# A four-layer gated trunk on eight cores: the dilated attention's third pattern scored for 1024 queries at once, one score task at a time, and weight slots released in halves

## The chip, the cores and the metric

The kernel runs on the 8 cores of one Trainium2 chip. Each core computes one batch element and none talks to another. The metric is the device time of the slowest core in microseconds. PE is TensorE, ACT is ScalarE, DVE is VectorE, POOL is GpSimd, SP is the engine whose queue issues most transfers.

## What is computed

Four layers with one final RMSNorm, per core on x of 2048 x 1024:

```python
h = rmsnorm(x, g_norm[l]);  proj = h @ w_in[l]          # 1024 x 9216
a_u, a_v, a_gate, q, k, v, b_gate, gate_logits = split(proj)
y_a = spatial_gating(gelu(a_u), gelu(a_v), ...) * silu(a_gate)
y_b = dilated_attention(q, k, v) * silu(b_gate)          # 16 heads of 64
x = x + (sigmoid(g_a) * (y_a @ w_proj_a) + sigmoid(g_b) * (y_b @ w_proj_b)) @ w_out
```

The attention sums three patterns (window, dilation) = (128,1), (512,4), (2048,16), each over blocks of 128 keys, with an ALiBi penalty and a causal mask, and divides by the common softmax sum. In the third pattern the keys are split into 16 residues of 128 keys each, and every query meets the 128 keys of its own residue.

## The kernel before

Each layer runs through these stages on PE: the rows of V (`v_rows`), the projections of Q and K for the first pair of heads, the attention with the projections of the next pair folded in, the gate of branch B (`bg`), the merge of B, branch A, its merge, and the output projection (`out_rows`). The change touches the first three.

**Weights.** They come in chunks of 1024 x 256 through four slots (`NSLOT`, `m.W`), read by POOL's queue in the order of use. `acquire()` waits for the next chunk, `release(n)` notes that PE has come far enough for the oldest n slots to be overwritten. POOL waits for that before it issues the load of the chunk four places later (line 1000).

**V.** `v_rows(l, n0, n1)` makes 32 groups of 16 matmuls of 256 columns. Group n works on half of the columns of V (two chunks) and on 128 rows of the sequence, by `v_group(n)`: four groups of one half, then four of the other, through the sequence. All four chunks are acquired at n = 0 and released in twos at n = 27 and n = 31. A group of four rows needs the normalised input HT of its quarter of the sequence, for which PE waits at n = 0, 8, 16, 24. DVE makes HT in `norm` (line 764). Each group's result goes by way of a staging tile to DRAM (`vd`), from where the attention reads it back with other strides.

**Attention.** It goes over 8 pairs of heads hp, and for each over four blocks b of 512 queries, so over n = 4 hp + b from 0 to 31. For each n there are five tasks of scores: four of kind s12 (two pieces of the first or second pattern, at b > 0 eight matmuls of 128 columns, fewer at b = 0) and one of kind s3 (the third pattern for 512 queries: 16 residues x 2 heads, 32 matmuls of 32 columns). A task's scores fill two PSUM banks (pair 0/1 or pair 2/3, in turns), one ACT instruction of 128 x 1024 makes the exponentials into one of four tiles PT (`weights_of`), one DVE instruction multiplies them by the mask (`mask`), and PE multiplies them with V into the outputs (`values`), which lie in banks 5 to 7. Once the last values of an n are in, ACT takes a logarithm of each head's sum and one exponential (`normalise`, two of 64 x 512 and one of 128 x 512), and DVE scales the outputs. Between the tasks PE does the Q and K projections of the next pair of heads, in halves of four matmuls of 512 columns (`qk_half`), all in bank 4, which DVE empties with a cast (lines 814 and 817). For hp = 7 there are none of these.

The order is written out by hand for each engine (loops at lines 370, 631, 853). For one n, PE does: scores 0; half of Q; values 2 of n-1; scores 1; values 3 and 4 of n-1; the other half of Q; scores 2 and 3; K; scores 4; values 0 and 1. ACT does: weights 0, masks, weights 1, normalise of n-1, weights 2, 3, 4. Both run strictly in this order.

**V read back.** For each hp SP loads VL0, VL2 and VL1 (768 KB each, lines 1022, 1034, 1028), in this order. VL0 has two buffers, VL1 and VL2 one each, so VL2 of hp is issued when the last third-pattern values of hp-1 are done, and VL1 when the last second-pattern values are.

Of the kernel before, what the change touches and what calls it, by code (L numbers as in the profile page):

```python
# [22 lines left out]
class Mem:  # L23


    def __init__(self, nc):
# [18 lines left out]
        self.WSM = self.new([8, 128], BF16)  # L45
        self.BSR = self.new([1024], BF16)
# [10 lines left out]
        self.DD = self.at(t + 8192, [512], F32)  # L57
        self.MK = [self.at(t + 10240 + i * 2560, [2, 2, 256], BF16) for i in range(2)]
        self.MK3 = [self.at(t + 10240 + i * 2560 + 2048, [2, 128], BF16) for i in range(2)]
# [27 lines left out]
def task(n, i):  # L87

    hp, b = n // 4, n % 4
    kind = "s3" if i == (0 if b == 3 else 2) else "s12"  # L90
    a = ((0, 4, 6, 0, 2) if b == 3 else (0, 2, 0, 4, 6))[i]
    return hp, kind, b, a


def v_group(n):

    return n // 4 % 2, n // 8 * 4 + n % 4
# [61 lines left out]
def tensor_program(eng, m, ps, sem, v, n_chunks):  # L159
# [52 lines left out]
    def v_rows(l, n0, n1):  # L212

        for n in range(n0, n1):
            half, i = v_group(n)
            if n == 0:
                v_weights[:] = [acquire() for _ in range(4)]
            if n % 8 == 0:
                eng.wait_ge(sem["ht"], (l * 4 + n // 8 + 1) * 8)
# [7 lines left out]
            if n in (27, 31):  # L227
                release(2)
# [25 lines left out]
    for l in range(NL):  # L254
# [3 lines left out]
        def qk(hp, w, s, bank):  # L258
# [3 lines left out]
            if hp % 2 == 1 and w == 1 and s == 3:  # L262
                release(2)
# [3 lines left out]

        def scores(n, i):

            if n >= 32:  # L270
                return
            hp, kind, b, a = task(n, i)
            t = 5 * n + i
            bank = 2 * (t % 2)
            if i == 0 or kind == "s3":

                for w, s in [(0, b), (1, b)] if kind == "s12" else [(1, s) for s in range(4)]:
                    k = ("qk", l, hp, w, s)
                    eng.wait_ge(sem["evac"][v.bank[k]], v.evac[k])
            begin(("s", l, t), bank, bank + 1)  # L280
            qt, kt = m.QT[hp % 2], m.KT[hp % 2]

            def both(cols, k, pat, u):
                for hh in range(2):
                    r = slice(hh * 64, hh * 64 + 64)
                    q = queries_of(qt[r, 512 * b:512 * (b + 1)], pat, u)
                    out = ps[bank + hh][:, cols]
                    if pat < 2:
                        out = out.rearrange("p (a m) -> p a m", a=(16, 4)[pat])
                    ins = mm(out, kt[r, k], q, True, True)  # L290
                return ins

            if kind == "s12":
                for u in range(2):
                    pat, nq, kprev, kcur, _, _ = pieces(b)[a + u]
                    if kprev is not None:
                        both(slice(u * 256, u * 256 + 128), kprev, pat, nq)
                    ins = both(slice(u * 256 + 128, u * 256 + 256), kcur, pat, nq)
            else:
                for r in range(16):  # L300
                    ins = both(slice(r * 32, (r + 1) * 32), slice(r, S, 16), 2, r)
            end(("s", l, t), ins)

        opened = set()

        def values(n, i):
            if not 0 <= n < 32:
                return
            hp, kind, b, a = task(n, i)
            t = 5 * n + i  # L310
            if b == 0:

                if kind == "s3":
                    eng.wait_ge(sem["vl2"], 16 * (l * 8 + hp + 1))
                elif a == 0:
                    eng.wait_ge(sem["vl0"][hp % 2], 16 * (l * 4 + hp // 2 + 1))
                elif a == 4:
                    eng.wait_ge(sem["vl1"], 16 * (l * 8 + hp + 1))
# [202 lines left out]
def scalar_program(eng, m, ps, ps2, sem, v):  # L521
# [65 lines left out]
    for l in range(NL):  # L587
# [26 lines left out]
        def normalise(n):  # L614
            if n < 0:
                return
# [527 lines left out]
```

## Time and profile before

| | |
|---|---|
| median of 3 runs | 3785.77 us (3782.17 to 3786.29) |
| the profiled execution | 3783.69 us |
| its span, slowest core | 3782.2 us (cores 3762.4 to 3782.2) |
| PE busy | 3547.2 us, 94% |
| DVE / ACT busy | 1713.8 us, 45% / 1670.3 us, 44% |

The rows below are of core 7, the slowest. Times inside the trace count from the start of its span. A bracket at a row's end gives the idle time of the engine before it and what ended it. PEclk is the granted TensorE clock: 1.00 is 2.4 GHz, 0.50 is 1.2 GHz. In a row of windows each busy time is followed by its count of instructions in parentheses.

### The profile page before, as it was taken

The numbers are of one execution on the slowest core, as the hardware profiler recorded it, in microseconds if no ns is written. First come the engines' busy times: TensorE is split into PE (matmuls) and PEld (weight loads), VectorE is DVE, ScalarE is ACT, GpSimd is POOL, SyncE is SP. The second block draws the span as 40 slices with busy tenths as digits, with TensorE's granted clock in tenths as the row PEclk, the third lists the DMA queues.
The fourth block names the chain that finished last, engine by engine and source line by source line (L and its number), as shares of the span: only waits on it lengthen the run. The fifth ranks groups of instructions, "written<-read, shape, count | busy, mean of one in ns | idle before, by whom it ended". The sixth has DMA issues, their size and how long they took to land.

```text
span 3782.2 us, 80678 instructions; the slowest of 8 cores (3762.4 to 3782.2 us)
## 1 busy us (share of the span) xinstructions
PE 3547.2 (94%) x31168; PEld 2072.3 (55%) x31168; DVE 1713.8 (45%) x2713; ACT 1670.3 (44%) x2573; POOL 184.3 (5%) x216
## 2 busy tenths in 40 slices
PE   5889899999989989999989998999999998999997
PEld 4656545544556654644465665474446666456444
DVE  3365522543546642354345663244343666224435
ACT  3377723421247752432225774152122777325213
POOL 0000000000000000000100000000010000000000
PEclk8999899999999989999999998999999998999999
DMA  5543322323462322222444332222254242223224
GB/s 133 107 79 83 66 34 34 40 29 48 80 122 63 88 48 38 35 37 31 57 98 85 88 71 50 39 35 34 34 67 123 63 99 55 45 34 40 29 39 118
DMA packets 443456, 236.36 MB, mean 62 GB/s; under 512 B 204624, under 2 KB 438352, under 8 KB 443088
## 3 DMA queue, kind: packets, MB, share of 16 engines
q0 software_dynamic: 216448, 109.07, 22.6%
q1 hardware_dynamic: 226640, 122.13, 11.5%
q8 instruction: 261, 4.28, 0.5%
q14 instruction: 107, 0.88, 0.1%
HBM read 306.68 MB, written 33.55 MB: 90 GB/s over the span
## 4 chain that ended last, share of the span: by engine, by line
PE 87%; DMA 8%; DVE 2%; issue 1%; ACT 1%; POOL 0%; SPq 0%; DVEq 0%; ACTq 0%; POOLq 0%
PE ps L178 86%; DMA arena<-vd 5%; DMA arena<-w_in 2%; ACT arena L523 1%; DVE arena L764 1%; DVE arena L814 1%; PE ps L237 0%; PE ps L517 0%; DVE arena L739 0%; DMA arena<-x 0%; PE ps L417 0%; POOL arena L1000 0%; DVE arena L788 0%; DVE arena L917 0%; SPq L1005 0%
## 5 line engine op out<-in xcount | busy, mean ns | idle before, releaser
L178 PE MATMUL ps<-arena 128*128 128x512 bf16 (+5 forms) x30880 | 3502.5, 278 | 180.5 <-DMA arena<-vd 69.5
L178 PEld LDWEIGHTS ps<-arena 128*128 128x128 bf16 (+1 forms) x30880 | 2033.2, 108 | 1647.7 <-issue 382.7
L523 ACT ACTIVATE arena<-ps 128x512 bf16<-128x512 f32 (+3 forms) x1760 | 1295.9, 750 | 1838.6 <-PE ps L178 1785.0
L739 DVE TENSOR_TENSOR arena<-ps,arena 128x512 bf16<-128x512 f32 (+3 forms) x800 | 529.3, 673 | 942.1 <-PE ps L178 863.4
L739 DVE TENSOR_TENSOR arena<-arena 128x1024 bf16<-128x1024 bf16 (+2 forms) x1028 | 625.0, 621 | 418.7 <-ACT arena L523 397.7
L523 ACT ACTIVATE arena<-arena 128x512 f32<-128x512 f32 (+4 forms) x528 | 262.5, 531 | 152.0 <-DVE arena L739 126.7
L1000 POOL DMA_DIRECT2D arena<-w_in x144 | 126.2, 879 | 2342.2 <-PE ps L178 2237.7
L814 DVE CAST arena<-ps 128x512 bf16<-128x512 f32 x128 | 88.5, 691 | 328.2 <-PE ps L178 328.2
L917 DVE SCALAR_TENSOR_TENSOR arena<-arena,ps 128x512 bf16<-128x512 bf16 x128 | 87.8, 686 | 67.4 <-ACT arena L523 67.4
L817 DVE CAST arena<-ps 128x512 bf16<-128x512 f32 x128 | 88.5, 691 | 59.4 <-PE ps L178 56.2
L764 DVE SCALAR_TENSOR_TENSOR arena<-arena 128x512 bf16<-128x512 f32 (+1 forms) x160 | 107.5, 744 | 13.7 <-ACT arena L523 13.7
L782 DVE CAST arena<-ps 128x512 bf16<-128x512 f32 x64 | 43.8, 689 | 136.3 <-PE ps L178 136.3
L922 DVE SCALAR_TENSOR_TENSOR arena<-arena 128x512 bf16<-128x512 bf16 x128 | 88.5, 692 | 13.7 <-DVE arena L917 0.5
L682 ACT ACTIVATE arena<-arena 128x512 bf16<-128x512 f32 x128 | 80.7, 631 | 12.0 <-ACT arena L523 0.4
L523 ACT ACT_TABLE_LOAD x29 | 37.2, 1283 | 100.1 <-DVE arena L748 32.0
L237 PE MATMUL ps<-arena 128*128 128x128 f32 x128 | 24.2, 348 | 31.5 <-DMA arena<-x 17.1
L1000 POOL DMA_DIRECT2D arena<-w_o x32 | 28.0, 876 | 300.0 <-PE ps L178 300.0
L237 PEld LDWEIGHTS ps<-arena 128*128 128x128 f32 x128 | 19.1, 180 | 36.2 <-issue 35.8
L1000 POOL DMA_DIRECT2D arena<-w_pb x16 | 14.0, 873 | 480.4 <-PE ps L178 480.4
L1000 POOL DMA_DIRECT2D arena<-w_pa x16 | 14.0, 874 | 404.0 <-PE ps L178 404.0
L908 DVE TENSOR_SCALAR arena<-arena 128x1024 bf16<-128x1024 bf16 x64 | 25.7, 480 | 8.3 <-ACT arena L523 8.3
L748 DVE TENSOR_SCALAR arena<-ps 128x512 f32<-128x512 f32 x20 | 13.8, 692 | 30.5 <-PE ps L178 30.5
(16 smaller groups left out, 99.3 us busy)
## 6 DMA issues: line engine op xcount, KB each, us to landing
arena<-w_in POOLq DMA_DIRECT2D x144, 512.0 KB, 7.3
arena<-vd SPq DMA_DIRECT2D x96, 768.0 KB, 11.0
vd<-arena SPq DMA_DIRECT2D x128, 192.0 KB, 1.9
arena<-w_o POOLq DMA_DIRECT2D x32, 512.0 KB, 5.8
arena<-x SPq DMA_DIRECT2D x16, 512.0 KB, 14.5
arena<-w_pb POOLq DMA_DIRECT2D x16, 512.0 KB, 5.6
arena<-w_pa POOLq DMA_DIRECT2D x16, 512.0 KB, 5.7
out<-arena SPq DMA_DIRECT2D x16, 512.0 KB, 5.9
```

Source lines behind the costliest of these rows:

```text
L178: return eng.matmul(out, lhsT=lhsT, rhs=rhs, start=start, stop=stop, skip_group_check=True)
L237: ins = eng.transpose(ps[half][:, c4 * 128:(c4 + 1) * 128], m.XS[i % 8][:, ct * 128:(ct + 1) * 128], m.IDT)
L523: return eng.activation(out=out, in_=in_, func=func, scale=scale)
L682: eng.activation(out=m.JUNK, in_=gg, func=AF.Square, scale=1.0, accum_out=m.SSQ[:, hb, i:i + 1]).then_inc(sem["ssq"], 1)
L739: return eng.tensor_tensor(out=out, in0=a, in1=b, op=op)
L764: eng.scalar_tensor_tensor(out=out, in0=x, scalar=g, in1=m.RSTD[s], op0=ALU.mult, op1=ALU.mult).then_inc(sem["ht"], 1)
L782: eng.tensor_copy(out=m.VST[n % 6].rearrange("p a (h c) -> p a h c", h=3)[:, :, 0:3:2, :], in_=ps[bank][:, :].rearrange("p (a h c) -> p a ...
L814: eng.tensor_copy(out=m.QT[hp % 2][:, s * 512:(s + 1) * 512].rearrange("p (r m) -> p r m", r=16), in_=ps[bank].rearrange("p (m r) -> p r m ...
L817: eng.tensor_copy(out=m.KT[hp % 2][:, s * 512:(s + 1) * 512], in_=ps[bank]).then_inc(sem["evac"][bank], 1)
L917: eng.scalar_tensor_tensor(out=sg, in0=sg, scalar=1.0, in1=ps[bank][:, :], op0=ALU.add, op1=ALU.mult).then_inc(sem["evac"][bank], 1)
L922: eng.scalar_tensor_tensor(out=uu, in0=uu, scalar=0.5, in1=sg, op0=ALU.mult, op1=ALU.mult).then_inc(sem["ug"], 1)
L1000: eng.dma_start(out=m.W[i % NSLOT], in_=w.rearrange("(kt p) f -> p kt f", p=128)).then_inc(sem["w"][i % NSLOT], 16)
```

## The change

**Third pattern.** Its scores are taken once for every two n (an even n and the next), for 1024 queries, in two tasks of 8 residues: `scores3(n, 0)` and `scores3(n, 1)`, each with 16 matmuls of 64 columns and the same strided keys as stationary operand. Both write banks 2 and 3. They have their own tiles PT3, and their exponentials and masks (`weights_of3`, `mask3`) are as large as before. The values of the third pattern, `values3(n)`, stay as they were, 32 matmuls of 32 columns for each n. So there are ten score tasks for two n, as before.

**Order.** The loops go over two n at a time. Each n now has four s12 tasks, and (for the odd and the even n alike) no two of them are adjacent; in the even n `scores(n, 1)` and `scores3(n, 1)` are. The second pattern comes first for b = 3 and last otherwise. The tile PT of task i is reused by task i of the next n.

**Slots.** `v_group` takes the first 8 groups from half 0, 4 from half 1, 8 from half 0, 12 from half 1. The chunks of half 0 are acquired at n = 0 and released at n = 19, those of half 1 acquired at n = 8 and released at n = 31. PE's wait for HT now stands before the groups of half 0 with i = 0, 4, 8, 12, so at n = 0, 4, 12, 16. The two Q and K chunks of a pair hp = 2j, 2j+1 are no longer released at their last use, but after `values3(n)` at b = 0 of the odd hp. The bias row of branch A is loaded by POOL before chunk 18 of the layer instead of chunk 4.

```diff
 def v_group(n):
-    return n // 4 % 2, n // 8 * 4 + n % 4
+    if n < 8:
+        return 0, n
+    if n < 12:
+        return 1, n - 8
+    if n < 20:
+        return 0, n - 4
+    return 1, n - 16
...
-            if n == 0:
-                v_weights[:] = [acquire() for _ in range(4)]
-            if n % 8 == 0:
-                eng.wait_ge(sem["ht"], (l * 4 + n // 8 + 1) * 8)
+            if n in (0, 8):
+                v_weights[2 * half:2 * half + 2] = [acquire(), acquire()]
+            if half == 0 and i % 4 == 0:
+                eng.wait_ge(sem["ht"], (l * 4 + i // 4 + 1) * 8)
...
-            if n in (27, 31):
+            if n in (19, 31):
                 release(2)
...
+        def scores3(n, half):
+            if n >= 32:
+                return
+            hp, b = n // 4, n % 4
+            bank = 2
+            if half == 0:
+                for w, s in ((0, b), (0, b + 1), (1, 0), (1, 1), (1, 2), (1, 3)):
+                    projected(hp, w, s)
+            begin(("t", l, n, half), bank, bank + 1)
+            q = m.QT[hp % 2][:, 512 * b:512 * (b + 2)].rearrange("p (c r m) -> p r c m", c=2, r=16)
+            for j in range(8):
+                r = 8 * half + j
+                ins = both(bank, slice(j * 64, j * 64 + 64), m.KT[hp % 2][:, r:S:16], q[:, r, :, :], 2)
+            end(("t", l, n, half), ins)
...
         def values3(n):
...
+            if b == 0 and hp % 2 == 1:
+                release(2)
...  (PE)
-        for n in range(33):
+        for n in range(0, 34, 2):
             scores(n, 0)
             qk_half(n, 0, 0)
             values(n - 1, 2)
-            scores(n, 1)
+            values3(n - 1)
+            scores3(n, 0)
             values(n - 1, 3)
-            values(n - 1, 4)
             qk_half(n, 0, 1)
-            scores(n, 2)
-            scores(n, 3)
+            scores(n, 1)
+            scores3(n, 1)
             qk_half(n, 1, 0)
             qk_half(n, 1, 1)
-            scores(n, 4)
-            if n < 32:
-                values(n, 0)
-                values(n, 1)
+            scores(n, 2)
+            values(n, 0)
+            scores(n, 3)
+            values(n, 1)
+            scores(n + 1, 0)
+            qk_half(n + 1, 0, 0)
+            values(n, 2)
+            values3(n)
+            values(n, 3)
+            qk_half(n + 1, 0, 1)
+            scores(n + 1, 1)
+            qk_half(n + 1, 1, 0)
+            qk_half(n + 1, 1, 1)
+            scores(n + 1, 2)
+            values(n + 1, 0)
+            scores(n + 1, 3)
+            values(n + 1, 1)
...  (ACT)
-        for n in range(33):
+        for n in range(0, 34, 2):
             weights_of(n, 0)
             masks(n)
+            normalise(n - 1)
+            weights_of3(n, 0)
             weights_of(n, 1)
-            normalise(n - 1)
+            weights_of3(n, 1)
             weights_of(n, 2)
             weights_of(n, 3)
-            weights_of(n, 4)
+            weights_of(n + 1, 0)
+            masks(n + 1)
+            normalise(n)
+            weights_of(n + 1, 1)
+            weights_of(n + 1, 2)
+            weights_of(n + 1, 3)
...  (DVE)
+            mask(n - 1, 2)
+            mask(n - 1, 3)
             mask(n, 0)
             next_qk(n, 0)
+            normalise(n - 1)
+            mask3(n, 0)
             mask(n, 1)
-            normalise(n - 1)
+            mask3(n, 1)
             next_qk(n, 1)
             mask(n, 2)
             mask(n, 3)
+            mask(n + 1, 0)
+            next_qk(n + 1, 0)
+            normalise(n)
+            mask(n + 1, 1)
+            next_qk(n + 1, 1)
...  (POOL)
-    bias_at = {52 * l + NSLOT: l for l in range(NL)}
+    bias_at = {52 * l + 18: l for l in range(NL)}
```

## Rows read from the trace of the kernel before

**Rows 1.** The page: busy time, and the chain that ended last by engine.

```profile
PE 3547.2 (94%) x31168; PEld 2072.3 (55%) x31168; DVE 1713.8 (45%) x2713; ACT 1670.3 (44%) x2573; POOL 184.3 (5%) x216
PE 87%; DMA 8%; DVE 2%; issue 1%; ACT 1%; POOL 0%; SPq 0%; DVEq 0%; ACTq 0%; POOLq 0%
```

**Rows 2.** Waits of PE: us in total, times, longest.

```profile
PE ps L178 <- DMA arena<-vd: 69.5, 32, 6.6
PE ps L178 <- DMA arena<-w_in: 53.2, 7, 10.1
PE ps L178 <- ACT arena L523: 32.5, 18, 2.6
PE ps L178 <- DVE arena L814: 10.4, 28, 0.4
```

**Rows 3.** Windows: us; busy PE, PEld, DVE, ACT, POOL; PEclk; DMA share; GB/s.

```profile
314.50:349.30 34.80, 34.43 (x559) 23.23 (x557) 24.00 (x37) 28.25 (x38) 0.74 (x1) 1.00 0.27 70
3176.80:3211.10 34.30, 22.24 (x440) 18.65 (x441) 17.35 (x27) 25.24 (x32) 0.33 (x1) 0.75 0.44 79
1343.70:1382.90 39.20, 25.12 (x453) 21.12 (x452) 18.02 (x28) 25.89 (x32) 0.99 (x2) 0.65 0.40 69
```

**Rows 4.** Groups by shape, PE: one s3 task in 248.30 to 249.31, two s12 from 266.70.

```profile
L178 PE MATMUL ps<-arena 64*128 64x32 bf16 x32 | 1.2, 211 | 0.0
...
L178 PE MATMUL ps<-arena 64*128 64x128 bf16 x8 | 0.4, 223 | 0.0
```

**Rows 5.** Groups by shape, whole trace: busy, mean ns of one, idle before.

```profile
L178 PE MATMUL ps<-arena 128*128 128x512 bf16 x10400 | 2334.4, 382 | 46.6 <-DMA arena<-w_in 32.4 <-DVE arena L814 10.4 <-DVE arena L739 2.7
L523 ACT ACTIVATE arena<-ps 128x1024 bf16<-128x1024 f32 x640 | 630.7, 1020 | 355.7 <-PE ps L178 355.5
L523 ACT ACTIVATE arena<-ps 64x512 f32<-64x512 f32 x256 | 151.6, 592 | 30.9 <-PE ps L178 26.0 <-issue 0.8
```

**Rows 6.** Timeline of ACT: weights and a normalise, then the next weights.

```profile
255.47 2.24 ACT L523 ACTIVATE arena<-ps 128x1024 bf16<-128x1024 f32 x3 [0.38 <-PE ps L178]
257.80 0.64 ACT L523 ACTIVATE arena<-arena 128x512 f32<-128x512 f32 x1
258.43 1.94 ACT L523 ACTIVATE arena<-ps 128x1024 bf16<-128x1024 f32 x2
```

**Rows 7.** Timeline of DVE, then of PE: bank 4 emptied at b = 3.

```profile
266.87 0.69 DVE L814 CAST arena<-ps 128x512 bf16<-128x512 f32 x1 [2.10 <-PE ps L178]
...
267.71 1.67 PE L178 MATMUL ps<-arena 128*128 128x512 bf16 x7 [0.37 <-DVE arena L814]
```

**Rows 8.** Timeline of PE at two changes of hp in layer 3.

```profile
2965.04 1.28 PE L178 MATMUL ps<-arena 128*128 128x32 bf16 x40 [1.27 <-DMA arena<-vd]
2967.45 21.68 PE L178 MATMUL ps<-arena 128*128 128x128 bf16 x340 [1.13 <-DMA arena<-vd]
...
3038.61 1.28 PE L178 MATMUL ps<-arena 128*128 128x32 bf16 x40 [1.34 <-DMA arena<-vd]
```

**Rows 9.** Windows: the granted clock around stalls of PE (columns as in Rows 3).

```profile
3030.00:3038.30 8.30, 7.27 (x94) 4.36 (x92) 6.16 (x10) 7.32 (x10) 0.00 (x0) 1.00 1.31 228
...
2966.70:2970.10 3.40, 2.65 (x12) 1.28 (x13) 0.00 (x0) 2.19 (x4) 0.00 (x0) 0.50 0.80 218
...
205.30:215.50 10.20, 7.11 (x96) 4.44 (x97) 2.58 (x4) 4.41 (x6) 0.00 (x0) 0.50 0.72 185
...
109.00:113.20 4.20, 2.43 (x23) 1.96 (x21) 3.79 (x6) 0.60 (x1) 0.00 (x0) 1.00 0.03 10
```

**Rows 10.** DMA issues around 2992.6, then around 2953: median us to landing.

```profile
arena<-vd SPq DMA_DIRECT2D x2, 768.0 KB, 5.8
...
arena<-vd SPq DMA_DIRECT2D x2, 768.0 KB, 10.9
arena<-w_in POOLq DMA_DIRECT2D x2, 512.0 KB, 7.8
```

**Rows 11.** Timeline of PE: the V rows and the first Q of layer 1.

```profile
999.96 61.48 PE L178 MATMUL ps<-arena 128*128 128x256 bf16 x528 [6.88 <-DMA arena<-w_in]
1068.42 45.40 PE L178 MATMUL ps<-arena 128*128 128x512 bf16 x540 [6.98 <-DMA arena<-w_in]
```

**Rows 12.** Windows: the clock after those two waits.

```profile
997.20:1004.00 6.80, 4.04 (x20) 2.81 (x21) 0.36 (x1) 0.00 (x0) 0.00 (x0) 0.50 0.35 46
1065.50:1072.30 6.80, 3.88 (x10) 1.43 (x11) 0.20 (x1) 0.00 (x0) 0.00 (x0) 0.50 1.29 181
```

**Rows 13.** Timeline of DVE, layers 0 and 1, then PE: the last quarter of HT.

```profile
106.20 5.39 DVE L764 SCALAR_TENSOR_TENSOR arena<-arena 128x512 bf16<-128x512 f32 x8 [1.82 <-ACT arena L523]
...
1022.05 5.38 DVE L764 SCALAR_TENSOR_TENSOR arena<-arena 128x512 bf16<-128x512 f32 x8
...
112.34 21.12 PE L178 MATMUL ps<-arena 128*128 128x256 bf16 x192 [1.77 <-DVE arena L782]
143.53 6.75 PE L178 MATMUL ps<-arena 128*128 128x512 bf16 x22 [10.07 <-DMA arena<-w_in]
```

More of the change, by code:

```diff
@@ L261, in qk, with both, projected @@
             project(("qk", l, hp, w, s), bank, qk_w[hp // 2][w], (hp % 2) * 128, s)
-            if hp % 2 == 1 and w == 1 and s == 3:
-                release(2)
         for ii in range(8):
             qk(0, ii % 2, ii // 2, ii)
+        def both(bank, cols, k, q, parts):
+            for hh in range(2):
+                r = slice(hh * 64, hh * 64 + 64)
+                out = ps[bank + hh][:, cols].rearrange("p (a m) -> p a m", a=parts)
+                ins = mm(out, k[r, :], q[r], True, True)
+            return ins
+        def projected(hp, w, s):
+            k = ("qk", l, hp, w, s)
+            eng.wait_ge(sem["evac"][v.bank[k]], v.evac[k])
         def scores(n, i):
@@ L271, in scores @@
                 return
[L272 to L302, printed above, removed]
@@ L304, in tensor_program @@
-        opened = set()
+            hp, b, a = task(n, i)
+            bank = 0 if n % 2 == 0 and i == 1 else 2 * (i % 2)
+            if i == 0:
+                projected(hp, 0, b)
+                projected(hp, 1, b)
+            begin(("s", l, n, i), bank, bank + 1)
+            kt = m.KT[hp % 2]
+            block = m.QT[hp % 2][:, 512 * b:512 * (b + 1)]
+            for u in range(2):
+                pat, nq, kprev, kcur, _, _ = pieces(b)[a + u]
+                q = queries_of(block, pat, nq)
+                if kprev is not None:
+                    both(bank, slice(u * 256, u * 256 + 128), kt[:, kprev], q, (16, 4)[pat])
+                ins = both(bank, slice(u * 256 + 128, u * 256 + 256), kt[:, kcur], q, (16, 4)[pat])
@@ new lines, in tensor_program, with product, open_outputs, out_bank @@
+        opened = set()
+        def product(n, hh, values, p, out):
+            key = ("o", l, n, hh)
+            first = key not in opened
+            opened.add(key)
+            return mm(out, values[:, 0:128] if hh == 0 else values[:, 64:192], p, first, False)
+        def open_outputs(n):
+            for hh in range(2):
+                if ("o", l, n, hh) not in opened:
+                    begin(("o", l, n, hh), 5 + (2 * n + hh) % 3)
+        def out_bank(n, hh):
+            return ps[5 + (2 * n + hh) % 3]
```

145 lines of the change are left out of this document (77 added, 68 removed).

## Prediction, made before the changed kernel ran

> **What bounds the kernel now.** I read the page first: PE is busy for 94% of the span and holds 87% of the chain that ended last, while ACT and DVE are under half busy [rows 1]. So the question is what PE waits for, and what work it has. The waits of PE come next [rows 2]: 69.5 us for V read back (`vd`), 53.2 us for weights (`w_in`), 32.5 us for ACT, 10.4 us for the cast that empties bank 4 (28 times 0.37, once per layer and pair of heads with projections, at b = 3). Then I looked at a pair of heads without a DMA wait by windows: in 34.8 us PE is busy for 34.43 and ACT for 28.25 [rows 3]. PE has no air there except the 0.37 us. ACT has 19% left, and that is little, because its order is fixed: an instruction that waits holds up all behind it. In hp 7, without projections, PE is busy for 22.2 of 34.3 us, ACT for 25.2: there the chain over ACT sets the pace, at a mean clock of 0.75.
>
> **Weights for V and Q.** PE waits 6.88 us at the first V rows of layer 1 and 6.98 us at its first Q [rows 11]; with their counterparts in the other layers and the 10.07 us in layer 0 [rows 13] these are the whole 53.2. Both go. The first V rows need only the two chunks of half 0, whose slots came free two output-row steps earlier. The first Q needs the slots released at n = 19 instead of 27, that is 12 groups of 1.75 us (21.12 us for 192 matmuls [rows 13]) before the end of V, 21 us, against 7 to 8 us from issue to landing. After each wait the clock was 0.50 while PE worked for 4.04 and 3.88 us [rows 12], which cost half of it: about 5 us at three V starts, 8 us at four Q starts. Against it stands layer 0: PE now needs the last quarter of HT at n = 16 instead of n = 24. DVE ends it at 106.20 + 5.39 = 111.6 us, and before, groups 16 to 19 (7.0 us) ran ahead of that, group 20 starting at 112.34 [rows 13]. Now group 20 starts at 111.7 + 7.0 = 118.7, 6.4 us later, and some 8 us of idle bring a slow clock, 2.5 us more. In the later layers HT's last quarter is ready in time: in layer 1 at 1022.05 + 5.38 = 1027.4 [rows 13], and group 16 would come some 6 us behind that, counted from group 2 at 14 groups of 1.75 us. Sum: -53.2 - 13 + 9 = **-57 us**.
>
> **V read back.** The long waits stand at the odd hp, where in the same microsecond two Q and K chunks are loaded: the `vd` transfers take 10.9 us to land then and 5.8 us without [rows 10]. The release after `values3` of the odd hp moves the chunks some 10 us behind them. At even hp PE didn't wait. Now VL1 is issued right behind VL2 (before, 2.1 us later), and PE wants VL1 about 9.5 us after the issue, so 5.8 us, or even 8, are in time. I take all 69.5 us as gained, plus 3 us lost to a late VL1 in layer 0, where loads and chunks start together. The clock fell at twelve such changes of pair: in layer 3 for 3.4 us with PE busy 2.65, in layer 0 for 10.2 us with PE busy 7.11 [rows 9]; half of that is 1.3 to 3.6 us each, 25 us in all. Sum: **-91.5 us**.
>
> **Wide scores.** An s3 task has 32 matmuls in 1.01 us, and 8 matmuls of 128 columns take 0.24 us [rows 4]: 31 ns each, at 32 and at 128 columns alike. So one of 64 columns costs the same 31 ns from both sides, and 32 of them per two n replace 64: -1.0 us. PE loses about 0.17 us where it enters and leaves a run of scores, and there are nine runs per two n instead of eight: -0.8 us. For the 14 pairs of n with projections in 4 layers: **-45 us** (-56 to -34). The exponentials and masks don't shrink: ten of 128 x 1024 for two n as before.
>
> **A new wait for ACT.** Both halves of the wide scores use banks 2 and 3. `scores3(n, 1)` must wait for the exponentials of `scores3(n, 0)`, which stand on ACT behind `normalise(n-1)`, and this waits for `values(n-1, 3)`, which PE does after `scores3(n, 0)`. From there ACT needs 258.43 - (255.47 + 1.02) = 1.94 us for the normalise [rows 6] and 1.02 for the exponentials [rows 5], and PE resumes 0.15 us after a bank is emptied (cast to 267.56, PE at 267.71 [rows 7]): 3.1 us. PE has half of Q (four of 2334.4/10400 = 0.224 us [rows 5], 0.95 with the change of shape) and `scores(n, 1)` (0.25). It stalls for 1.9 us. Behind it on PE wait K, the next scores and values; nothing else is late in that time. Thirteen even n per layer (n = 0 has no normalise; hp 7 below), 52 x 1.9 = **+98 us**. The bounds are 1.6 and 2.1 us.
>
> **The cast.** At b = 3 PE ran two score tasks after the end of Q and restarted at 267.71, 1.01 us after 266.70 [rows 4, 7], stalling for 0.37. In every odd n only one score task of 0.33 us stands there now: 0.68 us, 56 times, less the old 10.4: **+28 us**. In the even n the 1.9 us cover it.
>
> **The clock at the new wait.** The rows show both outcomes [rows 8, 9]: stalls of 1.27 and 1.13 us close together were followed by 3.4 us at 0.50; 1.34 us (1.03 of them inside the stretch of 8.3 us) left it at 1.00, and so did 1.77 us among dense 256-column matmuls in layer 0. The new 1.9 us stand next to dense Q and K matmuls, but also to narrow ones. I take a fall at 22 of the 52, at 1.5 us (half of 3.4 us, less what narrow work doesn't lose): **+33 us**, between 0 and 88.
>
> **Hp 7.** Four layers took 34.3 to 39.2 us [rows 3], about 36.4 in the mean, some 31 without the `vd` waits counted above. By the same steps as for the new wait, the changed order needs 8.5 us from one normalise to the next in the even n and 7.5 in the odd one, 16 for two n against 14.4 now. With a tail and a clock at 0.50 for half the time I get 37: 6 us more than 31, **+24 us** in four layers (+8 to +40).
>
> Sum: -57 - 91.5 - 45 + 98 + 28 + 33 + 24 = **-10 us**. The profiled execution took 3783.7 us, so 3773; the median of the runs lies 2 above it: **3775**.
>
> **The rivals.**
> *The clock holds.* If no 1.9 us stall brings it down, 33 us less: 3742. For it: 1.77 us left it at 1.00 [rows 9]. Against it: 1.27 and 1.13 us didn't. Chance 0.2. The Trainium skill (TensorE: Matmul & The Clock Gate, "Why this matters for your kernels") asks only that no gaps of more than about 3 us come between bursts of matmuls; by that rule this case would be the likeliest. The trace doesn't agree with it: the two shorter stalls of rows 8 were enough.
> *The clock falls at nearly every new wait* (the slower side). It decides from about 35 of the 52 on. At all of them, 1.7 us each, it is 55 us above the forecast: 3830. For it: near the new stall stand narrow score matmuls, like those beside the falls of rows 8. Against it: three quarters of a microsecond or more of dense work next to it. Chance 0.17.
> *V read back comes late.* VL2 and VL1 now leave together at all 28 changes of pair. If VL1 is 1 us late at each, with a slow clock at half of them (1.7 us), it is 28 + 24 = 52 us: 3827. For it: with weights in flight they took 10.9 us [rows 10]. Against it: 5.8 without, and 9.5 at hand. Chance 0.1.
> *The even spacing does what it says* and PE doesn't wait for ACT at `scores3(n, 1)`: 98 + 33 us less, 3644. It needs `normalise` out of the way, and ACT's order forbids that. Chance 0.06.
>
> **How the numbers follow.** The forecast has 0.47, with a range of its own from 3750 to 3805, by the bounds of the wait, the scores and hp 7. A measurement can tell about 0.2% (7.6 us) from no change, so faster ends at 3778.2 and slower begins at 3793.4. Faster: 0.2 + 0.06 + 0.22 of the forecast = 0.48. Slower: 0.17 + 0.1 + 0.08 = 0.35. Same: 0.17. The range from 3718 to 3835 leaves out the last rival and the far ends of the second and third.
>
> **What would show it.** PE's waits: `vd` and `w_in` near zero but for 8 us in layer 0, ACT at 52 x 1.9 + hp 7, above 110 us; the casts near 38 us. The s3 group has 2048 matmuls of 64 columns. A pair of heads with projections takes 38.0 us at full clock instead of 34.8. A window over an even n shows the idle time right before the second wide task. The prediction is wrong if that wait is under 1 us, if VL1 or VL2 is waited for at even hp, or if the clock is at 0.50 in most pairs.

## The result, and the profile after

The kernel after takes 3833.06 us (median of 8 runs, lowest 3823.31) against 3785.06 us for the kernel before in the same session: a ratio of 1.0121, interval 1.0106 to 1.0137. It is **1.2% slower**, 48 us. The forecast was 3775, 10 us faster than before, with a faster kernel as the likeliest outcome; the kernel moved the other way. The time lies in the range by 2 us, at its slow end. The profiled execution took 3824.91 us, its slowest core (core 2) has a span of 3823.3 us, and the eight cores lie between 3813.1 and 3823.3.

In some runs the cores of one die show a lower granted clock and take longer; the two medians above count these runs (without them they are about 3830 and 3784 us), the ratio and all medians and ratios below do not.

The page after, busy time and the chain by engine, which answer to [rows 1]:

```profile
PE 3493.9 (91%) x28714; PEld 2019.2 (53%) x29120; DVE 1732.5 (45%) x2713; ACT 1653.6 (43%) x2573; POOL 184.3 (5%) x216
PE 84%; ACT 5%; issue 4%; DVE 4%; DMA 3%; SPq 1%; ACTq 0%; DVEq 0%
```

From the trace of this core 406 records of 512-column matmuls are missing. Where one is missing PE looks idle, so its busy time is too low (core 5, whose trace is complete, has 3529.7 us), and "issue" and the waits ahead of 512-column matmuls are too high. DMA fell from 8% of the chain to 3%, ACT rose from 1% to 5%, DVE from 2% to 4%, and "issue" from 1% to 4% (3% on core 5). The waits of PE say it in us, with their times and the longest; they answer to [rows 2]. The first three rows are of core 2, the last two of core 5:

```profile
PE ps L188 <- ACT arena L571: 127.0, 71, 2.8
PE ps L188 <- DVE arena L801: 31.1, 28, 2.7
PE ps L188 <- DMA arena<-vd: 12.1, 8, 3.2
...
PE ps L188 <- DVE arena L876: 33.7, 56, 0.6
PE ps L188 <- issue: 11.2, 59, 0.3
```

Weights are gone from the list and `vd` fell from 69.5 to 12.1 (1.6 to 7.4 on the other cores); ACT went from 32.5 to 127.0 and the casts (L876) from 10.4 to 33.7, 56 of them. L801 is the line of the masks. New are 59 short pieces of "issue", 11.2 us in all; the complete traces of the kernel before have none. (Core 2 shows 38.8 us of casts and 29.8 us of "issue"; the difference is the missing records.)

The attention of layer 1 in the kernel after as a window (us; busy PE, PEld, DVE, ACT, POOL; PEclk; DMA share; GB/s), then the stages of all layers, measured from PE's first matmul of one to that of the next:

```profile
1083.50:1412.40 328.90, 267.03 (x3820) 175.21 (x3875) 190.91 (x279) 219.77 (x296) 7.00 (x8) 0.92 0.34 71
```

| stage, sum of its layers | before, us | after, us | change |
|---|---|---|---|
| V's first row to first Q (4) | 295.5 | 267.9 | -27.6 |
| first Q to first scores (4) | 63.6 | 54.8 | -8.8 |
| gate of B to the next V, with its wait (3) | 1597.2 | 1578.1 | -19.1 |
| attention (4) | 1205.5 | 1301.3 | +95.8 |

So outside attention the change gives 55 us (forecast: 57), and inside it costs 95.8, where the terms of the prediction add to +46.5. Of the miss by the profiled executions (3825 against 3773) 49 us lie in attention.

The timeline of PE after, 39 us at the full clock in layer 3, on core 1, whose trace is complete (start, busy span, instructions, and in brackets the idle time before), and the same stretch as a window:

```profile
2946.05 8.55 PE L188 MATMUL ps<-arena 64*128 64x64 bf16 x128 [1.99 <-ACT arena L571]
2955.19 6.14 PE L188 MATMUL ps<-arena 128*128 128x512 bf16 x90 [0.59 <-DVE arena L876]
2961.50 2.43 PE L188 MATMUL ps<-arena 64*128 64x64 bf16 x36 [0.17 <-issue]
2965.92 7.89 PE L188 MATMUL ps<-arena 64*128 64x64 bf16 x110 [1.99 <-ACT arena L571]
2974.42 6.22 PE L188 MATMUL ps<-arena 128*128 128x512 bf16 x92 [0.61 <-DVE arena L876]
2980.81 2.44 PE L188 MATMUL ps<-arena 64*128 64x64 bf16 x36 [0.17 <-issue]
2985.23 2.99 PE L188 MATMUL ps<-arena 64*128 64x64 bf16 x22 [1.99 <-ACT arena L571]
...
2946.05:2985.23 39.18, 33.58 (x493) 21.64 (x493) 24.61 (x37) 27.81 (x39) 1.75 (x2) 1.00 0.44 89
```

From one `scores3(n, 1)` to the next are 19.87 and 19.31 us: 39.2 us for a pair of heads, where 38.0 were predicted and 34.8 measured before [rows 3]. The two waits for ACT in it are 3.98 us and the two for the cast 1.20, so 34.0 us are left for PE's own work, against 34.43 before [rows 3]. It should have been 32.8. The timeline of ACT in the same stretch shows the reason of the long wait as predicted: the first half's exponentials (the x3 group begins with them) stand behind the normalise, and this behind PE.

```profile
2962.94 1.20 ACT L571 ACTIVATE arena<-ps 64x512 f32<-64x512 f32 x2 [2.52 <-PE ps L188]
...
2964.77 3.01 ACT L571 ACTIVATE arena<-ps 128x1024 bf16<-128x1024 f32 x3
```

Groups by shape of the kernel after, core 2 (busy us, mean ns of one, idle before):

```profile
L188 PE MATMUL ps<-arena 128*128 128x128 bf16 x4288 | 364.4, 227 | 38.3 <-DVE arena L801 26.0 <-DMA arena<-vd 12.1
...
L188 PE MATMUL ps<-arena 64*128 64x64 bf16 x2048 | 88.9, 228 | 137.6 <-ACT arena L571 124.1 <-issue 13.3
```

Before, the 64x32 scores (4096 of them) were busy for 149.9 us: the wide ones save 61 us of busy time, a little more than the 56 predicted. But the same 4288 value matmuls of 128x128, whose work did not change, went from 329.4 to 364.4 us at the same mean of one (228 and 227 ns). So they overlap less. In the new order each task of values stands alone between tasks of other shapes; that this is the reason is likely, but no run changes it alone. (A group's busy time also counts what overlaps other groups, so these differences don't simply add up to PE's time. The gaps of "issue" ahead of the wide scores, 13.3 us here, are 10.9 to 11.3 on the complete cores.)

### The profile page after: what moved, and what is told of

It is laid out like the page before. It is cut to its first block, busy times and chain, and to the rows that moved or that the text cites. A ratio compares the mean times of both kernels' runs of the same rounds, so it can differ in the third digit from the quotient of the medians.

```text
span 3823.3 us, 76109 instructions; the slowest of 8 cores (3813.1 to 3823.3 us)
## 1 busy us (share of the span) xinstructions
PE 3493.9 (91%) x28714; PEld 2019.2 (53%) x29120; DVE 1732.5 (45%) x2713; ACT 1653.6 (43%) x2573; POOL 184.3 (5%) x216
## 4 chain that ended last, share of the span: by engine, by line
PE 84%; ACT 5%; issue 4%; DVE 4%; DMA 3%; SPq 1%; ACTq 0%; DVEq 0%
PE ps L188 83%; ACT arena L571 5%; DMA arena<-vd 2%; DVE arena L826 1%; DVE arena L876 1%; DVE arena L801 1%; PE ps L247 1%; SPq L1109 1%; PE ps L565 0%; DMA vd<-arena 0%; DMA arena<-x 0%; PE ps L465 0%; DVE arena L850 0%; ACTq L575 0%; DVE arena L992 0%
## 5 line engine op out<-in xcount | busy, mean ns | idle before, releaser
L188 PE MATMUL ps<-arena 128*128 128x512 bf16 (+5 forms) x28426 | 3447.2, 283 | 275.3 <-ACT arena L571 127.0
L188 PEld LDWEIGHTS ps<-arena 128*128 128x128 bf16 (+1 forms) x28832 | 1979.0, 104 | 1741.8 <-issue 484.0
L801 DVE TENSOR_TENSOR arena<-ps,arena 128x512 bf16<-128x512 f32 (+3 forms) x800 | 529.4, 673 | 1020.2 <-PE ps L188 871.1
L801 DVE TENSOR_TENSOR arena<-arena 128x1024 bf16<-128x1024 bf16 (+2 forms) x1028 | 634.4, 623 | 453.6 <-ACT arena L571 427.8
L876 DVE CAST arena<-ps 128x512 bf16<-128x512 f32 x128 | 88.5, 691 | 255.3 <-PE ps L188 255.3
L879 DVE CAST arena<-ps 128x512 bf16<-128x512 f32 x128 | 88.4, 691 | 54.6 <-PE ps L188 52.0
L850 DVE COPY arena<-ps 128x512 f32<-128x512 f32 x16 | 11.0, 690 | 34.2 <-PE ps L247 34.2
```

The costliest lines, as they stand in the source:

```text
L188: return eng.matmul(out, lhsT=lhsT, rhs=rhs, start=start, stop=stop, skip_group_check=True)
L801: return eng.tensor_tensor(out=out, in0=a, in1=b, op=op)
L876: eng.tensor_copy(out=m.QT[hp % 2][:, s * 512:(s + 1) * 512].rearrange("p (r m) -> p r m", r=16), in_=ps[bank].rearrange("p (m r) -> p r m ...
L879: eng.tensor_copy(out=m.KT[hp % 2][:, s * 512:(s + 1) * 512], in_=ps[bank]).then_inc(sem["evac"][bank], 1)
```

## Experiments

### The slot part alone

The kernel before, with `v_group`, its acquires and its release at n = 19 as after; the release of the Q and K chunks, here behind `values(n, 4)`:

```diff
-            if hp % 2 == 1 and w == 1 and s == 3:
-                release(2)
...
+                if b == 0 and hp % 2 == 1:
+                    release(2)
```

> The kernel before with the slot part alone: the new order of the V groups, chunks acquired and released by halves, the Q and K chunks released after the third-pattern values at b = 0 of the odd hp. Scores, order and tiles as before. Theory: the w_in waits (53 us) and the vd waits at odd hp (69.5 us in all, less what stays at layer starts) go, with about 38 us of slow clock behind them, against 9 us more in layer 0: 3785 - 140 = 3645 (3635 to 3670). Rival: the vd waits stem from the late issue of VL2 itself and stay; then only the 57 us of the V and Q starts are gained: 3728.

Measured: 3656.93 us, ratio 0.9673 (0.9644 to 0.9701). The waits of PE:

```profile
PE ps L184 <- ACT arena L529: 32.6, 18, 2.6
PE ps L184 <- DMA arena<-vd: 14.3, 10, 5.1
```

It is 3.3% faster than before: the slot part is worth some 125 us by this ratio (136 by the same kernel's later one, below), where the prediction's terms for it are -57 and -91.5; 14.3 us of `vd` remain on this core (1.7 to 10.5 on the others) where it left 3. ACT and the casts (10.4 us) stay where they were.

### The attention part alone

The kernel after, with `v_group`, its acquires and all its releases as before:

```diff
-            if b == 0 and hp % 2 == 1:
-                release(2)
...
+                if hp % 2 == 1 and w == 1 and s == 3:
+                    release(2)
```

> The changed kernel with the slot part undone: V groups, acquires and releases as in the kernel before; wide scores and the new order stay. Theory, if the two parts add: the changed kernel loses the 57 us of the V and Q starts again, and the vd transfers collide with the chunks again, 50 to 90 us: 3833 + 57 + 70 = 3960 (3920 to 3990). Rival: the slower attention hides the late vd transfers, so that only the 57 us come back: 3890.

Measured: ratio 1.0410 (1.0365 to 1.0455), from two runs of 3935.79 and 3935.32 us.

```profile
PE ps L182 <- ACT arena L564: 129.1, 72, 2.9
PE ps L182 <- DMA arena<-vd: 58.4, 17, 7.0
PE ps L182 <- DMA arena<-w_in: 52.6, 7, 8.3
```

The loss of 4.1% and the gain of 3.3% by the slots add to 0.8%, near the 1.2% of the whole. The prediction had the attention part at +138 us (98 + 28 + 33 + 24 - 45); by this ratio it is 155, and on top of the slots (3823 against 3656, lowest times) 167.

### Which half of the slot part

The kernel before, with only the release of the Q and K chunks moved:

```diff
-            if hp % 2 == 1 and w == 1 and s == 3:
-                release(2)
...
+                if b == 0 and hp % 2 == 1:
+                    release(2)
```

> The kernel before with one thing changed: the two Q and K chunks are released after the third-pattern values at b = 0 of the odd hp instead of at their last use. V groups and their chunks as before. Theory: the vd waits at the odd hp are a collision with the chunks loaded in the same microsecond, so nearly all of the 69.5 us go with some 25 us of slow clock behind them, and the w_in waits (53 us) stay: 3785 - 85 = 3700 (3690 to 3715); the V part is then worth the other 45 to 55 us of the slot part alone (3657). Rival: the chunks only use idle time of the DMA engines and VL2 is late by its own release, so that less than 30 us are gained: 3755 or more.

Measured: 3702.5 us, ratio 0.9773, with a wide interval (0.9640 to 0.9906); lowest 3698.91.

```profile
PE ps L178 <- DMA arena<-w_in: 50.4, 7, 9.9
PE ps L178 <- ACT arena L521: 33.6, 18, 2.6
```

The waits for `vd` shrink to 0.4 us (3.2 at most on any core) though not one `vd` load was moved: what made them late was the two chunks loaded in the same microseconds, as the prediction read from [rows 10]. This release is worth some 80 us by the lowest times and 85 by the ratio (36 to 136 by its interval), and V's order and release roughly the other 40 to 50.

### Widening alone: the same order with narrow scores

```diff
-                ins = both(bank, slice(j * 64, j * 64 + 64), m.KT[hp % 2][:, r:S:16], q[:, r, :, :], 2)
+                for c in range(2):
+                    ins = both(bank, slice(j * 64 + c * 32, j * 64 + c * 32 + 32), m.KT[hp % 2][:, r:S:16], q[:, r, c:c + 1, :], 1)
```

> The changed kernel with each 64-column score matmul split into two of 32 columns, same keys, same order, same waits: 4096 instead of 2048, so that it prices the wide scores alone. Theory of the prediction: every such matmul costs 31 ns whatever its columns, so each of the two tasks takes 0.5 us more and neither is hidden: 56 x 1.0 = 56 us, and up to 8 more in hp 7: 3889 against 3833. Rival: a 64-column matmul costs more than one of 32, so that widening gave less: the narrow task takes 1.0 us and the wide one 0.6, so 0.4 us per task and 45 us or less: 3878 or below.

Measured: 3888.09 us, ratio 1.0277 (1.0241 to 1.0313), which is 59 us above the kernel after (1.0277 less 1.0121, of 3785). Below the groups stands a pair of heads at the full clock (core 5), cut like the window of the kernel after.

```profile
L188 PE MATMUL ps<-arena 128*128 128x128 bf16 x4288 | 374.5, 231 | 32.8 <-DVE arena L802 25.9 <-DMA arena<-vd 5.4 <-issue 1.5
L188 PE MATMUL ps<-arena 64*128 64x32 bf16 x4096 | 150.6, 211 | 137.4 <-ACT arena L572 125.7 <-issue 11.2
...
3092.54:3133.79 41.25, 35.53 (x559) 23.61 (x557) 24.57 (x37) 27.86 (x39) 1.75 (x2) 1.00 0.44 85
```

The theory holds: a matmul of 64 columns costs what one of 32 does, 1.0 us per two n. What ate the gain is the order, and this run separates the two. Of the 41.25 us 5.2 are waits for ACT and the cast, as in the kernel after, and some 36.0 are PE's own work. The kernel before does the same matmuls in 34.4 us, so the new order costs 1.6 us per pair of heads, 0.8 for two n; the wide scores then take 2.0 us per pair off again (36.0 to 34.0), 1.0 for two n. With narrow scores the value matmuls are as dear (374.5 us) and the issue gaps and the wait for ACT are there as well.

### Taking ACT's wait away

On ACT, in the even n of the kernel after:

```diff
-            normalise(n - 1)
             weights_of3(n, 0)
+            normalise(n - 1)
             weights_of(n, 1)
```

> The changed kernel with one swap on ACT: the exponentials of the first wide score task stand ahead of normalise(n-1) instead of behind it. Theory: in the changed kernel PE waits for ACT 124 us ahead of the 64-column tasks (52 waits of 1.99 us in the even n with projections, the rest in hp 7), and about half of these waits bring a slow clock. With the swap the exponentials are done before PE asks, so these waits go, and with them some 30 us of slow clock: 3833 - 103 - 30 = 3700 (3690 to 3725). Rival: the loss lies in PE's own work (more changes between kinds of tasks), and the later normalise comes back as a wait for output banks or masks: then less than 60 us are gained, and the time stays above 3770.

Measured: 3745.39 us, ratio 0.9916 (0.9891 to 0.9942); profiled 3742.72. Some 80 us less than the kernel after, not 133.

```profile
PE ps L188 <- DVE arena L801: 66.7, 81, 2.7
PE ps L188 <- DVE arena L876: 34.2, 57, 0.6
PE ps L188 <- ACT arena L571: 21.9, 18, 2.2
PE ps L188 <- DVE arena L879: 19.2, 51, 0.4
```

The wait for ACT went as the theory says (127.0 to 21.9), and the mean clock of the slowest core rose from 0.970 to 0.980. But PE now arrives two microseconds earlier at what lies behind, and waits there: masks +35.6 us, the K cast (L879) +19.2, +55 in all, and the Q cast (L876) stays where it was (34.2; 33.7 on core 5 of the kernel after). Attention fell by 82 us (1301.3 to 1218.9) where 131 were priced: 105 us of waits gone, 55 come back, and the other 32 are near the 33 priced for the clock. Timeline of DVE in this kernel: Q cast, normalise, three masks, K cast.

```profile
2009.99 0.69 DVE L876 CAST arena<-ps 128x512 bf16<-128x512 f32 x1 [2.54 <-PE ps L188]
2011.76 1.41 DVE L801 TENSOR_TENSOR arena<-ps,arena 64x512 bf16<-64x512 f32 x2 [1.08 <-ACT arena L571]
2013.20 1.90 DVE L801 TENSOR_TENSOR arena<-arena 128x1024 bf16<-128x1024 bf16 x3
2015.13 0.69 DVE L879 CAST arena<-ps 128x512 bf16<-128x512 f32 x1
```

The K cast stands behind all three masks, and the normalise ahead of the masks for which PE waits.

### The cast, on top of that

On PE, in the odd n, on top of the last kernel:

```diff
-            values(n, 3)
             qk_half(n + 1, 0, 1)
+            values(n, 3)
             scores(n + 1, 1)
```

> The run with the swap on ACT, and on PE in the even n's second part the other half of Q is put ahead of values(n, 3), so that one value task and one score task lie between the end of Q and the start of K. Theory: 0.55 + 0.33 us now stand where 1.01 are needed, so the cast waits of 0.69 us (38.8 us in 56 waits) fall to 0.15 each, 30 us less than the swap alone: 3670. Rival: normalise(n) starts 0.95 us later and what waits for it on PE (output banks, the exponentials of the odd n) takes the gain: same as the swap alone within 8 us.

Measured: 3778.36 us, ratio 0.9990 (0.9977 to 1.0003), some 30 us worse than without it. The theory of this step fell:

```profile
PE ps L188 <- DVE arena L801: 111.6, 194, 2.8
PE ps L188 <- DVE arena L876: 12.6, 34, 0.6
```

The cast's wait went down by 21.6 us and the waits for masks up by 44.9. With `values(n, 3)` later, everything behind it on ACT and DVE is later. The new spacing has no slack for such a move.

### DVE's order

On DVE, in the even n, on the kernel with ACT's order changed:

```diff
-            normalise(n - 1)
             mask3(n, 0)
+            normalise(n - 1)
             mask(n, 1)
-            mask3(n, 1)
             next_qk(n, 1)
+            mask3(n, 1)
```

> The run with the swap on ACT, and on DVE in the even n: the mask of the first wide task ahead of the scaling of the outputs, and the cast of K ahead of the mask of the second wide task. Theory: what took the place of the ACT wait is DVE's order. In the run with the swap PE waits 0.67 to 0.77 us for mask(n, 1) and 0.37 for the cast of K in each even n, because DVE holds both behind the scaling, which waits for the later normalise, and behind the first wide mask. With the new order mask(n, 1) ends 0.65 us and the cast 1.3 us sooner: PE's waits for masks fall from 66.7 to some 35 us (most of it hp 7), those for the cast of K from 19.2 to near 0, and the time by 45 to 55 us against the swap alone. Rival: the waits are only passed on to the next in DVE's queue: less than 15 us.

Measured: 3713.25 us, ratio 0.9811 (0.9783 to 0.9839). That is 32 us less by medians, 30 by the lowest times and 40 by the ratios, so less than the 45 to 55 expected.

```profile
PE ps L188 <- DVE arena L801: 31.1, 39, 2.7
PE ps L188 <- DMA arena<-vd: 23.0, 11, 3.5
```

Both new waits are gone (66.7 to 31.1, and 19.2 to nothing), and part of that comes back as V read back: 23.0 us on the slowest core, 2.6 to 15.9 on the others (5.7 on the slowest core without this step).

### Two score tasks ahead of the cast

On PE, in the odd n, on top of the last kernel:

```diff
             scores(n + 1, 1)
+            scores(n + 1, 2)
             qk_half(n + 1, 1, 0)
             qk_half(n + 1, 1, 1)
-            scores(n + 1, 2)
```

> The run before with scores(n+1, 2) put directly behind scores(n+1, 1) in the odd n, so that two score tasks lie between the end of Q and K, as in the kernel before the change. Theory: the cast waits in the odd n fall from 0.6 to 0.37 us (two adjacent tasks also save 0.1 to 0.17 us of change of shape), 56 times: 15 to 22 us less than the run before. Rival: only the sum of score work between two projections counts and the exponentials of the odd n come later by as much: same within 8 us.

Measured: ratio 0.9792, but with an interval of 0.9688 to 0.9896; lowest 3688.59, profiled 3721.34 (seven cores between 3667 and 3707, the slowest at 3719.8).

```profile
PE ps L188 <- DMA arena<-vd: 43.5, 17, 4.4
PE ps L188 <- DVE arena L876: 19.7, 52, 0.5
```

The cast's wait fell by 14 us (from 33.9), `vd` rose by 20 on the slowest core. Within this one execution the waits for `vd` go from 5.1 us on one core to 43.5 on another, so this loss varies by core and moment. The timelines of SP and of PE in layer 1 of the slowest core show how it comes about:

```profile
1106.03 0.52 SPq L1109 DMA_DIRECT2D arena<-vd  x1
1106.65 1.67 SPq L1103 DMA_DIRECT2D arena<-vd  x1
...
1118.01 4.14 PE L188 MATMUL ps<-arena 128*128 128x128 bf16 x60 [3.73 <-DMA arena<-vd]
```

VL1 (L1103) is issued 0.6 us behind VL2 (L1109), and PE gets it at 1118.0, 11.4 us later, with no weights of this core in flight (the next are issued at 1119.8). The prediction had taken 5.8 us, or 8, and 9.5 at hand; here PE wanted it after 7.6.

### VL1 ahead of VL2

On SP, on top of the last kernel:

```diff
+            load_v1(hp)
             load_v2(hp)
-            load_v1(hp)
```

> The run with two adjacent score tasks, and on SP VL1 loaded ahead of VL2 at each change of pair. In that run PE's waits for vd have come back (43.5 us in 17 waits of the profiled core, none of them with weights in flight): VL1 is issued 0.6 us behind VL2 and takes 11 to 12 us to land, with PE asking for it after some 8.5. Theory: VL1 is late only because it queues behind VL2, whose release comes last; the second-pattern values end 3 us sooner, so VL1 can leave then and the waits fall below 15 us: 25 to 45 us less than the run before with the clock. Rival: the three transfers of 768 KB share one rate, VL2 becomes as late as VL1 was, and less than 10 us are gained.

Measured: 3681.28 and 3682.03 us, without an interval, against 3688.59 and 3721.34, in a session in which the kernel before was 9 us slower; relative to it the gain is 16 us by the lowest times, less than the 25 to 45 expected. The waits for `vd` fell from 43.5 us to 0.5 (2.6 at most on any core). So the late VL1 went away without VL2 becoming late. The edit does two things that this run doesn't part: VL1 stands first, and it leaves sooner, 2.5 us ahead of VL2 (issued at 1089.20 and 1091.68), because it no longer waits for VL2's release.

### Third-pattern values at another place

On PE, in the even n:

```diff
-            values(n - 1, 2)
             values3(n - 1)
+            values(n - 1, 2)
             scores3(n, 0)
```

> The changed kernel with values3(n-1) ahead of values(n-1, 2) in the even n, so that the first wide score task follows the 128-column values instead of the 32-column ones. In the changed kernel the third-pattern values take 0.80 us where other values follow and 1.12 where the wide scores follow, with an idle time of 0.17 us on PE that nothing released. Theory: this is the price of the sequence of shapes (64 stationary rows after many 32-column matmuls) and goes: 56 x 0.2 = 11 us less. Rival: it is the price of any entry into a score task with those strided keys, and moves with it: no change.

On the kernel after: one run of 3827.28 us, no interval, against 3824.91 for the profiled execution of the kernel after. Core 2 is no faster (3825.7 against 3823.3), core 0 is (3804.4 against 3818.4). What it changes locally is seen:

```profile
L188 PE MATMUL ps<-arena 64*128 64x64 bf16 x2048 | 88.9, 229 | 128.7 <-ACT arena L571 125.1 <-issue 3.4
```

The issue gaps ahead of the wide scores fell from 13.3 to 3.4 us (from 10.9 or 11.3 to at most 1.2 on the other cores with complete traces): they come where a wide task follows the 32-column values of the third pattern directly. Whether this pays in the whole kernel by itself is open.

### All repairs together, against the slots alone

The first is the kernel after with all four changes of order (ACT, DVE, two score tasks, VL1 first) and this swap of values on top of them; the second is the slot part alone once more, on the same chip.

```diff
-            values(n - 1, 2)
             values3(n - 1)
+            values(n - 1, 2)
             scores3(n, 0)
```

> The run with VL1 first, and values3(n-1) ahead of values(n-1, 2) in the even n. Theory: it takes the 0.2 us idle time ahead of the first wide task away (10 to 13 us in all, as in the changed kernel, where the rows of this pair went from 1.12 to 0.80 us behind the third-pattern values), and frees VL2 0.5 us sooner: 10 to 18 us less than the run with VL1 first. Rival: nothing beyond noise.

> The slot part alone once more, beside the two best versions of the whole change on the same chip. Theory: the new order of the attention costs PE about 0.65 us for two n in changes of shape, and the wide scores give 1.0 back, so that with all waits removed the best version of the whole change comes within 15 us of the slot part alone, on either side. Rival: the order can't be freed of its waits, and the slot part alone stays more than 15 us ahead: 3657 against 3672 or more.

Measured: 3664.95 us, ratio 0.9662 (0.9631 to 0.9693), and 3658.61 us, ratio 0.9639 (0.9601 to 0.9677). They can't be told apart. Against the run with VL1 first the swap of values gives 17 us by the profiled executions and 29 by the lowest times (10 to 18 were expected). The kernel with all repairs:

```profile
PE ps L188 <- DVE arena L801: 30.3, 36, 2.7
PE ps L188 <- DVE arena L876: 21.8, 58, 0.5
...
L188 PE MATMUL ps<-arena 128*128 128x128 bf16 x4288 | 362.6, 226 | 36.6 <-DVE arena L801 25.4 <-issue 2.4
L188 PE MATMUL ps<-arena 64*128 64x64 bf16 x2048 | 86.2, 224 | 5.4 <-ACT arena L571 3.4 <-issue 2.0
```

And the slots alone, by shape:

```profile
L184 PE MATMUL ps<-arena 128*128 128x128 bf16 x4288 | 324.8, 226 | 4.4 <-DMA arena<-vd 4.1 <-issue 0.3
...
L184 PE MATMUL ps<-arena 64*128 64x32 bf16 x4096 | 149.9, 212 | 0.1
```

The wide scores are busy for 63.7 us less and the value matmuls for 37.8 us more. The waits for masks and casts (30.3 + 21.8, against 4.8 and 10.4 with the slots alone) are 37 us more, those for ACT 11 us less (21.6 against 33.0): 63.7 less 37.8 less 37 plus 11 leaves nothing. Two cores with the same clock, 0.981, say it without shapes: on core 4 of each PE is busy for 3473.8 against 3512.3 us, 38.5 less, and the spans are 3644.7 against 3641.5. And a pair of heads at the full clock, with all repairs (core 5):

```profile
1107.32:1142.27 34.95, 33.32 (x497) 21.44 (x494) 23.91 (x37) 27.92 (x39) 0.00 (x0) 1.00 0.27 70
```

It has 0.94 us of waits and 34.0 of PE's own time, where the slots alone have 0.37 and 34.4, so nothing is gained. The gain of the wide scores is there, and goes back into the order that they came with: into less overlap between PE's own tasks, and into waits.

The way back from the kernel after, in lowest times of different sessions: 3823 as changed, 3739 without the wait for ACT, 3709 with DVE's order, 3689 with two score tasks (uncertain), 3681 with VL1 first, 3652 with the values swapped; 3644 for the slots alone.

## Why the prediction came out as it did

**Weights for V and Q: right.** -57 predicted, -55 by the stages. (Three times half of 4.04 us is 6 us, where the prediction has 5; that moves the sum by 1.) `w_in` is gone from the waits. Layer 0 pays for HT's last quarter ("some 8 us of idle"); timeline of PE after:

```profile
112.93 37.29 PE L188 MATMUL ps<-arena 128*128 128x256 bf16 x291 [8.26 <-DVE arena L826]
```

**V read back: right in cause, wrong in one sentence.** The collision with the chunks was the cause (release alone: `vd` gone). But "so 5.8 us, or even 8, are in time" failed: on the slowest core VL1 right behind VL2 can come after 10.5 us (issued at 1167.48, used at 1178.0) or 11.4. In the kernel after this core waited 12.1 us for `vd` in place of the 3 taken. One of these waits, 1.1 us at hp = 2 of layer 1, is among the prediction's own signs of being wrong: VL1 waited for at an even hp. The repairs that bring PE to the change of pair sooner brought out more of it: 5.7 us without the stall for ACT, 23.0 with DVE's order, 43.5 with two score tasks, each on its slowest core. The rival that named this had the mechanism right; it took a late VL1 at all 28 changes of pair, and in the kernel after there were 8 such waits on the slowest core and 1 to 6 on the others.

**Wide scores: the step that failed.** The price of a matmul was right: 31 ns, 56 us in all, and the narrow version is 59 us slower, 2.0 us per pair of heads at the full clock. The failure is the term "PE loses about 0.17 us where it enters and leaves a run of scores, and there are nine runs per two n instead of eight". It counted runs of scores and left out what stands between them. Before, tasks of values stood in twos; now nearly each is alone. The narrow version, with the same matmuls as before in the new order, prices that order at 0.8 us per two n (36.0 against 34.4 us for a pair of heads), where the term has 0.17. Of it 0.17 per two n are the issue gaps ahead of the wide tasks (11 us in all); the rest is lost overlap, seen in the 35.0 us more busy time of the value matmuls. So at the full clock PE's work for a pair of heads fell by 0.4 us (34.43 to 34.0), 0.2 per two n in place of 0.8: 12 us in place of 45.

**The new wait for ACT: right.** 1.99 us against 1.9, 13 times per layer. With those of hp 7 it makes 127.0 us; "above 110" was foretold. Here the sum lost 5 us. Its removal gave 80 us and not 131, since 55 us of it were covering waits that come next.

**The cast: right.** 33.7 us in 56 waits, 0.60 each, against 38 and 0.68 (core 5; the missing records make it 38.8 on core 2).

**The clock: right in number.** After 23 of some 50 such waits it was at 0.50 on the slowest core, after 24 to 28 on the others; 22 of 52 were taken. Which of the stalls bring it down no run shows. These two windows of the kernel after stand behind waits of the same length, 1.99 us:

```profile
2035.20:2055.10 19.90, 16.71 (x252) 11.20 (x257) 12.38 (x19) 13.52 (x19) 0.00 (x0) 1.00 0.13 31
...
2075.10:2078.50 3.40, 3.40 (x10) 0.94 (x11) 1.83 (x3) 1.08 (x2) 0.00 (x0) 0.50 0.00 0
```

The Trainium skill (TensorE: Matmul & The Clock Gate, "Why this matters for your kernels") asks that gaps between bursts stay under about 3 us. By that rule the first rival, 3742 us, was the likeliest; the trace does not agree, with 23 falls after stalls of 2 us.

**Hp 7: nearly right.** 37 us predicted, 37.3 measured in layer 0. Over the four layers, from the last projection to the gate of B, it takes 168.6 us against 149.4 in the slots alone: +19 for +24. The window of layer 0:

```profile
442.80:480.10 37.30, 23.09 (x417) 18.53 (x418) 18.38 (x28) 25.96 (x32) 1.76 (x2) 0.77 0.42 72
```

**The sum.** Of the 49 us, 33 are the wide scores, 9 are V read back and 5 the length of the wait; the cast and hp 7 give back 5 each. Up to 9 more are the clock: in the pairs with projections PE was busy for 91.8 us at 0.50, against 6.8 in the slots alone, and half the difference is 42 where 33 were taken. It is an upper bound, as the cost of a slow stretch was not measured by itself. A few us stay open. The deeper fault was to name a direction from -10 us, the difference of -193.5 and +183, where one term of 45 rested on a count of changes of shape at one price. The bound of that term (-56 to -34) did not reach what was measured, about -12 (56 times 0.22). That the time still fell inside the range is owed to its width, not to the sum.

## What to carry to other kernels

When a change widens matmuls and respaces them in one go, price the two apart: count every change of shape in PE's order, for the tasks between too, and not only those of the widened kind. Taking a stall away pays only as far as the next waiter lets it, so walk the queue of each other engine and the transfers with PE two microseconds earlier before writing down the gain. When records are missing from a trace, read idle times from a core whose trace is complete: here two thirds of the "issue" of the slowest core were such holes. Here the best that five repairs of the order could do was to tie with the weight slots given back by halves and nothing else.

## What the runs showed of the hardware beyond what I had expected

- Three loads of 768 KB issued within 2.4 us, with nothing else of this core in flight: the one in the second place reached PE 11.4 us after its issue (1106.65 to 1118.01), where I had taken 5.8 to 8. Placed first, and so issued 2.5 us ahead of the next, it cost PE nothing more (0.5 us of waits for `vd` in the whole run).
- The same program in one execution waited for these loads between 5.1 and 43.5 us, by core.
- The same 4288 matmuls at nearly the same mean of one (226 to 231 ns) are busy for 324.8 to 329.4 us in the order before and 362.5 to 374.5 in every version with the new order (slowest core of each).
- PE shows "issue" gaps of some 0.17 us where 64-column tasks follow the 32-column values: 58 to 60 of them, some 11 us, on each core with a complete trace. They are gone with other values in between.
- The clock was down after 23 to 28 of some 50 stalls of 1.99 us, by core, and up after the others: stalls of one length had both outcomes.
